# A hybrid decoder layer on one core: merge gates moved ahead, the recurrent branch later, top-256 taken in halves

**Profiler page.** One profiled execution on the slowest core, in us unless ns is written; L12 is line 12 of the kernel. 1 busy time (PEld: TensorE's weight loads), 2 busy tenths in 40 slices (PEclk: granted clock), 3 DMA queues, 4 the chain that ended last, 5 costly groups with the idle time before them and its releaser, 6 DMA issues.

```text
span 1882.8 us, 23167 instructions
## 1 busy us (share of the span) xinstructions
PE 1753.9 (93%) x9618; PEld 1496.4 (79%) x9618; DVE 1141.8 (61%) x1349; ACT 880.9 (47%) x979; POOL 119.3 (6%) x75
## 2 busy tenths in 40 slices
PE   7999889756999999999999899999999999996998
PEld 5998768645877877898799887888888788773998
DVE  4786646887871222232344477887887888884433
ACT  4443355444443434431133456775665666663332
POOL 0001003331420000000000000000000000000000
PEclk6999899887999999999999899999999999997999
DMA  7444433321553636456464578998998999994440
GB/s 229 126 123 123 126 92 90 90 67 67 149 151 98 204 103 187 126 156 251 137 163 134 160 265 285 366 367 295 341 341 288 342 337 348 342 306 130 114 118 29
DMA packets 386056, 365.51 MB, mean 194 GB/s; under 512 B 18404, under 2 KB 361620, under 8 KB 383832
## 3 DMA queue, kind: packets, MB, share of 16 engines
q1 hardware_dynamic: 381848, 345.07, 58.5%
q0 software_dynamic: 4096, 18.88, 2.8%
HBM read 353.19 MB, written 10.72 MB: 193 GB/s over the span
## 4 chain that ended last, share of the span: by engine, by line
PE 81%; DVE 11%; ACT 3%; DMA 3%; issue 2%; SPq 0%; POOL 0%; DVEq 0%; ACTq 0%
PE psum L1655 22%; PE psum L805 19%; PE psum L818 9%; PE psum L1642 7%; PE psum L880 6%; PE psum L767 2%; PE psum L1827 2%; PE psum L788 2%; PE psum L1849 2%; DMA arena<-in_w_br_attn 1%; PE psum L1824 1%; PE psum L873 1%; DVE weights_low L2247 1%; DVE arena L2397 1%; ACT weights_high L1939 1%
## 5 line engine op out<-in xcount | busy, mean ns | idle before, releaser
L1068 DVE TENSOR_TENSOR weights_low<-arena,weights_high 128x2048 fp32r<-128x2048 f32 x192 | 439.3, 2292 | 96.8 <-ACT weights_high L923 96.6
L1655 PE MATMUL psum<-input_high,weights_high 128*128 128x320 f32 x1264 | 407.9, 323 | 38.6 <-ACT arena L2004 24.9
L923 ACT ACTIVATE weights_high<-arena 128x2048 fp32r<-128x2048 f32 x192 | 367.5, 1915 | 107.2 <-PE psum L818 57.2
L1655 PE MATMUL psum<-input_low,weights_high 128*128 128x320 f32 x1264 | 396.1, 313 | 0.0
L1655 PE MATMUL psum<-input_high,weights_low 128*128 128x320 f32 x1264 | 395.5, 313 | 0.0
L1655 PEld LDWEIGHTS psum<-input_high,weights_high 128*128 128x128 f32 x1264 | 242.5, 192 | 53.9 <-ACT arena L2004 30.2
L1655 PEld LDWEIGHTS psum<-input_low,weights_high 128*128 128x128 f32 x1264 | 243.2, 192 | 1.0
L1655 PEld LDWEIGHTS psum<-input_high,weights_low 128*128 128x128 f32 x1264 | 242.7, 192 | 0.1
L2247 DVE TENSOR_TENSOR weights_low<-arena,weights_high 128x1024 fp32r<-128x1024 f32 x128 | 150.8, 1220 | 104.7 <-ACT weights_high L1939 104.6
L805 PE MATMUL psum<-weights_high,gathered_high 128*128 128x512 f32 x512 | 212.8, 416 | 1.3 <-DVE weights_low L1068 1.3
L1939 ACT ACTIVATE weights_high<-arena 128x1024 fp32r<-128x1024 f32 x162 | 162.0, 1050 | 95.0 <-PE psum L1655 59.8
(11 more groups left out here) (342 smaller groups left out, 2299.3 us busy)
## 6 DMA issues: line engine op xcount, KB each, us to landing
arena<-in_w SPq DMA_DIRECT2D x384, 512.0 KB, 5.6
arena<-in_w_in SPq DMA_DIRECT2D x64, 1024.0 KB, 5.5
arena<-in_w_out SPq DMA_DIRECT2D x16, 1024.0 KB, 5.9
arena<-in_w_ple_gate SPq DMA_DIRECT2D x16, 1024.0 KB, 7.2
arena<-in_w_br_rnn SPq DMA_DIRECT2D x8, 1024.0 KB, 5.3
arena<-in_w_br_attn SPq DMA_DIRECT2D x8, 1024.0 KB, 5.3
branch_spill<-arena SPq DMA_DIRECT2D x14, 320.0 KB, 6.5
arena<-branch_spill SPq DMA_DIRECT2D x1, 4480.0 KB, 16.6
```

The lines of the kernel that those rows point to most:

```text
L923: nc.scalar.activation(stage[m % STG][0][:], mslots[m % MRING], ACT.Identity).then_inc(s["high"], 1)
L1068: v.tensor_tensor(lo[:], mslots[m % MRING], hi[:].bitcast(F32), ALU.subtract).then_inc(s["split"], 1)
L1655: last = mm(acc[0:m, 0:T], x[:, P * k:P * k + m], y[:], start=(k == 0 and n == 0), stop=(k == KD - 1 and n == 2))
```

**Old kernel.**

| | before |
|---|---|
| median of 3 runs | 1892.11 us |
| the profiled execution's own time | 1884.58 us |
| its span | 1882.8 us |
| TensorE busy | 1753.9 us (93%) |
| VectorE busy | 1141.8 us (61%) |
| ScalarE busy | 880.9 us (47%) |
| GpSimd busy | 119.3 us (6%) |
| moved from and to memory outside | 365.51 MB, mean 194 GB/s |
| mean granted clock of TensorE | 0.960 of full speed |

**Task.**

```
h = rmsnorm(x, ln1)
xr, gr, q, k, v, qi, ki, wi, gm_r, gm_a = split(h @ w_in)     # 2048 -> 1024,1024,1024,256,256,512,64,8,2048,2048
q, k = rope(rmsnorm(q)), rope(rmsnorm(k));  qi, ki = rope(qi), rope(ki)
# attention: 8 indexer heads score the keys, the best 64 (prompt) or 256 (sample) are kept, then softmax over them
score = sum_h relu(qi_h . ki) * wi_h ;  keep = top_k(score) ;  attn = softmax(q . k[keep]) v[keep]
# recurrent branch: width-4 convolution, block-diagonal gates, a linear recurrence over the tokens
xc = conv4(xr);  r, i = sigmoid(xc @ w_a + b_a), sigmoid(xc @ w_x + b_x)
a = exp(-8 r softplus(-lam));  h_t = a_t h_(t-1) + sqrt(1 - a_t^2) i_t xc_t;  rnn = h_t * gelu(gr)
mixed = sigmoid(gm_r) * (rnn @ w_br_rnn) + sigmoid(gm_a) * (attn @ w_br_attn)
x = x + mixed @ w_out
x = x + moe(rmsnorm(x, ln2))                                   # 4 groups of 8 experts, top 1 group, top 2 experts
x = x + sigmoid(rmsnorm(x, ln3) @ w_ple_gate) * (p @ w_ple_proj)
```

**Patch.**

- The list of units is now: gma 0 to 15, gmr 0 to 11, the recurrent units, gmr 12 to 15; then, behind the last attention step, all attention projections, all recurrent projections, and the output. Before, the recurrent units came first and the recurrent projections were filled between attention steps as well.
- Between the prompt's selection and its attention 8 half units are filled in, not 10.
- What goes out and comes back is now 28 merge gates, before the branch projections are known. They are written through a ring of 8 tiles (the later place of the gelu gates), and come back in three transfers; the residual follows in a fourth.
- The rounds that find the 256th best score work on 128 partitions with 544 scores each, the two halves of a row side by side, where they worked on 64 partitions with 1088. Each half yields its own 256 best in order; one list reversed against the other, the larger of each pair, and the least of these, is the threshold.

```diff
@@ -144,31 +146,28 @@
     va, vb = load("v", 0), load("v", 1)
     unit("v", 0, [va, vb])
     unit("v", 1, [va, vb])
+    for j in range(KD):
+        unit("gma", j, [load("w_in", O_GMA + P * j, P)])
+    for j in range(KD - KEPT):
+        unit("gmr", j, [load("w_in", O_GMR + P * j, P)])
     for c in range(CR):
         unit("xr", c, [load("w_in", O_XR + P * c, P)])
         unit("gr", c, [load("w_in", O_GR + P * c, P)])
         if c:
             unit("ga", c - 1, [])
             unit("gx", c - 1, [])
-        if c == 3:
-
-            for j in range(2):
-                unit("gmr", j, [load("w_in", O_GMR + P * j, P)])
     unit("ga", CR - 1, [])
     unit("gx", CR - 1, [])
-    for j0 in range(0, KD, 4):
-        for j in range(j0 or 2, j0 + 4):
-            unit("gmr", j, [load("w_in", O_GMR + P * j, P)])
-        for j in range(j0, j0 + 4, 2):
-            n = load("w_br_rnn", P * j)
-            unit("brr", j, [n])
-            unit("brr", j + 1, [n])
-    for j in range(KD):
-        unit("gma", j, [load("w_in", O_GMA + P * j, P)])
+    for j in range(KD - KEPT, KD):
+        unit("gmr", j, [load("w_in", O_GMR + P * j, P)])
     for j in range(0, KD, 2):
         n = load("w_br_attn", P * j)
         unit("bra", j, [n])
         unit("bra", j + 1, [n])
+    for j in range(0, KD, 2):
+        n = load("w_br_rnn", P * j)
+        unit("brr", j, [n])
+        unit("brr", j + 1, [n])
     for j in range(KD):
         unit("out", j, [load("w_out", P * j)])
     return units, loads
@@ -183,12 +182,12 @@
 
 
 
-    first = next(i for i, u in enumerate(units) if u[0] == "xr")
+    first = next(i for i, u in enumerate(units) if u[0] == "gma")
     last = next(i for i, u in enumerate(units) if u[0] == "bra")
     fill, steps = [], []
     for n in range(first, last):
         fill.append(("split", n))
-        if units[n][0] not in ("brr", "ga", "gx"):
+        if units[n][0] not in ("ga", "gx"):
             fill.append(("half", n))
         fill.append(("unit", n))
 
@@ -214,7 +213,7 @@
     steps.append(("sc", 0))
     for part in range(3):
         steps.append(("ptk", part))
-    fill_in(10)
+    fill_in(8)
     rounds = iter(range(TOPK_S // 8))
 
...
@@ -356,7 +355,8 @@
     pool_steps = steps[steps.index(("sc", 0)):steps.index(("sel", 0))]
     on_pool = {t for what, i in pool_steps if what == "split" for t in split_before[i]}
     PER = 48
-    GSPILL = KD - 4
+    SPILLED = 2 * KD - KEPT
+    BACK = 22
 
     with ExitStack() as ctx:
...
@@ -447,7 +448,16 @@
         sq = arena[:, rope_at:rope_at + 2 * T].rearrange("p (b t) -> p b t", b=2)
         ropeb = arena[:, rope_at + 2 * T:rope_at + 4 * T].rearrange("p (b t) -> p b t", b=2)
         wiT = g_u[:, 0:T]
-        sgm = qiT
+        gate_ring, gates_kept = rnnT, qiT
+        gates_late = arena[:, kT_at:kT_at + (SPILLED - BACK) * T].rearrange("p (k t) -> p k t", k=SPILLED - BACK)
+
+        def gate(kind, i):
+
+            r = i if kind == "gma" else KD + i
+            if r < BACK:
+                return back[:, r, :]
+            return gates_late[:, r - BACK, :] if r < SPILLED else gates_kept[:, r - SPILLED, :]
+
         stT = take(CR * 32).rearrange("p (c s) -> p c s", c=CR)
         tail = take(CR * 36).rearrange("p (c s) -> p c s", c=CR)
@@ -466,6 +476,9 @@
         kxT = ktbuf.rearrange("p (b k) -> p b k", b=2)
         srelu = prob[:, 0:1024].rearrange("p (q k) -> p q k", q=2)
         work = ktbuf[:, 0:KEYS]
+        top_work = ktbuf[:, 0:HALF]
+        tops = ktbuf[:, KEYS:KEYS + TOPK_S]
+        tops_other = ktbuf[0:NS, KEYS + TOPK_S:KEYS + 2 * TOPK_S]
         eqb = ktbuf[:, KEYS:2 * KEYS]
         k_r = kraw.rearrange("p (g d) -> p g d", g=NPG)
@@ -1467,20 +1480,28 @@
                     router_loads(sp)
                 weight(n)
                 kind, j, _ = units[loads[n - 4][1]]
-                if j % 2 and (kind == "brr" or (kind == "gma" and j < GSPILL)):
+                r = {"gma": 0, "gmr": KD}.get(kind, SPILLED) + j - 1
+                if j % 2 and r < SPILLED:
 
                     for i in (j - 1, j):
                         sp.wait_ge(*freed(unit_at[(kind, i)]))
-                    r = (j if kind == "brr" else KD + j) - 1
                     sp.wait_ge(spill_out, 16 * (r // 2 + 1))
                     sp.dma_start(branch_spill[:, T * r:T * (r + 2)].rearrange("p (k t) -> p k t", k=2),
-                                 sgm[:, r % 4:r % 4 + 2, :]).then_inc(spill_out, 16)
+                                 gate_ring[:, r % CR:r % CR + 2, :]).then_inc(spill_out, 16)
+                spilled = branch_spill.rearrange("p (k t) -> p k t", k=SPILLED)
                 if loads[n][1] == first_bra + 1:
 
 
-                    sp.wait_ge(spill_out, 16 * ((KD + GSPILL) // 2 + 1))
+                    sp.wait_ge(spill_out, 16 * (SPILLED // 2 + 1))
                     sp.wait_ge(sa_vmm, NB)
-                    sp.dma_start(back, branch_spill.rearrange("p (k t) -> p k t", k=KD + GSPILL)).then_inc(spill_in, 16)
+                    sp.dma_start(back[:, 0:KD, :], spilled[:, 0:KD, :]).then_inc(spill_in, 16)
+                if loads[n][1] == first_bra + 5:
+                    sp.wait_ge(spill_in, 16)
+                    sp.dma_start(back[:, KD:BACK, :], spilled[:, KD:BACK, :]).then_inc(spill_in, 16)
+                    sp.wait_ge(spill_in, 32)
+                    sp.dma_start(gates_late, spilled[:, BACK:SPILLED, :]).then_inc(spill_in, 16)
+                if loads[n][1] == first_bra + 11:
+                    sp.wait_ge(spill_in, 48)
                     sp.dma_start(XT, x_spill.rearrange("p (k t) -> p k t", k=KD)).then_inc(spill_in, 16)
 
@@ -1859,13 +1880,14 @@
                 if what in todo:
                     todo[what](i)
 
-            pe.wait_ge(lru_done, CR)
             pe.wait_ge(sa_pT, NB)
-            for c in range(CR):
-                nc.tensor.transpose(bank(2 + c // 4)[0:36, P * (c % 4):P * (c % 4 + 1)], tail[:, c, :],
-                                    ident).then_inc(tail_mm, 1)
             pe.wait_ge(sa_out, NB)
             for u in range(first_bra, len(units)):
+                if u == first_brr:
+                    pe.wait_ge(lru_done, CR)
+                    for c in range(CR):
+                        nc.tensor.transpose(bank(2 + c // 4)[0:36, P * (c % 4):P * (c % 4 + 1)], tail[:, c, :],
+                                            ident).then_inc(tail_mm, 1)
                 unit(u)
                 if u >= first_out:
@@ -1954,7 +1976,7 @@
             def evac(u):
                 kind, i, _ = units[u]
                 acc = bank(u % 2)
-                if kind == "bra":
+                if kind == "brr":
                     act.wait_ge(mix_ready, i + 1)
                     input_high(i)
                 if kind in ("brr", "bra", "out"):
@@ -1996,7 +2018,7 @@
                         lru_root(i - 2)
                 elif kind == "gr":
                     if i == 0:
-                        act.wait_ge(spill_out, 16)
+                        act.wait_ge(spill_out, 16 * (SPILLED // 2 + 1))
                     nc.scalar.activation(rnnT[:, i, :], acc[:, 0:T], ACT.Gelu_apprx_tanh).then_inc(free, 1)
                 elif kind == "ga":
@@ -2016,10 +2038,13 @@
                     if i == CR - 1:
                         lru_root(CR - 1)
                 elif kind in ("gmr", "gma"):
-                    r = i if kind == "gmr" else KD + i
-                    if r >= 4:
-                        act.wait_ge(spill_out, 16 * (r // 2))
-                    nc.scalar.activation(sgm[:, i % 4, :], acc[:, 0:T], ACT.Sigmoid).then_inc(free, 1)
+                    r = i if kind == "gma" else KD + i
+                    if r < CR:
+                        act.wait_ge(spill_out, 16)
+                    elif r < SPILLED:
+                        act.wait_ge(spill_out, 16 * (r // 2 - CR // 2 + 2))
+                    out = gate_ring[:, r % CR, :] if r < SPILLED else gate(kind, i)
+                    nc.scalar.activation(out, acc[:, 0:T], ACT.Sigmoid).then_inc(free, 1)
 
             def highs(u):
...
@@ -2389,12 +2415,21 @@
                 v.tensor_tensor(score[0:NS, PAST:KEYS], score[0:NS, PAST:KEYS], C("nkb")[0:NS],
                                 ALU.add).then_inc(sc_read, 1)
                 dve.wait_ge(sc_read, 1)
-                link(v.tensor_copy(work[0:NS, :], score[0:NS, :]))
+                v.tensor_copy(top_work[0:NS, :], score[0:NS, 0:HALF])
+                link(v.tensor_copy(top_work[NS:P, :], score[0:NS, HALF:KEYS]))
 
             def tk(it):
-                link(v.max(small[0:NS, 24:32], work[0:NS, :]))
+
+                found = tops[:, 8 * it:8 * it + 8]
+                link(v.max(found, top_work))
                 if it < TOPK_S // 8 - 1:
-                    link(v.match_replace(work[0:NS, :], small[0:NS, 24:32], work[0:NS, :], FMIN))
+                    link(v.match_replace(top_work, found, top_work, FMIN))
+                    return
+
+
```

(43 more changed lines are left out.)

**Outcome.** Run time went down by 0.74%.

With the change the kernel takes 1875.62 us (median of 4 runs, 1874.77 to 1875.92), against 1890.14 us before (median of 4: the three runs above and one more): a ratio of 0.9926, 95% interval 0.991 to 0.9943. It is faster by 0.7%, 14.5 us where 54 were forecast.

The account below looks back on a forecast made before the run. TensorE was taken to bound the kernel almost everywhere, but held up where the change acts. About 50 us regained there, plus 24.9 us of early waits, less about 20 us: net about 54 us, giving 1838 us, range 1808 to 1872.

Parts of the forecast that it names:

- The jam: Between 350 and 450 us TensorE is held up by VectorE's crowded queue; about 50 of at most 60 us come back.
- the halved top-256 rounds: In the prompt's selection, halving the width of the MAX8 and MATCH_REPLACE8 rounds takes about 38 us off VectorE.
- A term counted twice: TensorE's 24.9 us of early waits for ScalarE's sigmoid on the recurrent gates, counted as saved beside the 50 us.
- The price in the sample attention: Recurrent operations between the sample attention's steps lose 3 us in each of six or seven batches, about 20 us.
- a chain with little slack: Sample attention: VectorE's row maximum, ScalarE's exponential and VectorE's scaling, with recurrent operations now standing in it.
- leave the early stretch, but most return later: The recurrent units' waits of 24.9 us go from early in the kernel; most come back between the sample attention's steps.
- The strongest way to the other side: Each of eight sample batches stalls 8.6 us: 69 us lost against 60 gained, ending near 1900 us; slower given 0.06.

**Why the prediction was too high in its gain.**

**Main cause.** The change emptied one hole of TensorE and dug another. Moving the recurrent branch out of the prompt's attention took 54.3 us of TensorE's idle time out (63.4 us between 200 and 500 us before, 9.1 between 200 and 450 after). Filling that branch into the sample attention put 48.6 us in (6.4 us between 500 and 850 us before, 55.0 between 450 and 800 after). The new idle time is mostly one wait, repeated: TensorE cannot go on until ScalarE has read the bank of a recurrent gate, and that read stands in ScalarE's queue behind the softmax exponential of the batch, two key copies and a weight tile. It cost 50.9 us: 45.5 in seven waits and 5.4 in one more. With only the gate units issued ahead of the logits and not behind them the kernel took 1821.09 us, 54.5 us less than the changed kernel, with one such wait (8.0 us) left.

**The jam and its worth: right in place, wrong in one cause.** The prediction said that TensorE is held up between 350 and 450 us (the jam), and that about 50 of at most 60 us would come back. They did: TensorE is busy for 50.00 us of 50 there after the change, at a granted clock of 1.00. It credited part of that to the halved top-256 rounds, 38 us off VectorE. The size was right (80.2 to 45.1 us), but no gain from it can be told: the kernel before with only the halved rounds took 1887.38 us against 1889.01, and the new order of units with the full rounds took 1878.24 us, a ratio to the kernel before of 0.9933, where the whole change has 0.9926. VectorE's high share in the jam, 37.7 to 45.0 us of each 50, was read as a full queue. But with the new order and the full rounds VectorE was busy for 40.6 and 43.0 us of each 50 in the same stretch, and TensorE for 49.5 and 48.3: a share as high holds nothing up once the recurrent branch is gone from there. What the trace shows in its place is a chain: at each of the three waits for the probability tile in the jam, that tile began 10.1 us behind the last of its own exponentials, with a recurrent channel's convolution and scan ahead of it in VectorE's queue. Most of the rounds only filled the time until ScalarE released the next recurrent step; with the halves alone VectorE waited 5.54 us there instead of 3.30. Two things besides are read from the trace, and no run varied them. Ahead of the longest of these waits (17.5 us) VectorE also worked from 373.47 to 384.44 us on the second half of the prompt's selection. And 4.5 of each 10.1 us went into two short writes that take 0.17 us each when GpSimd is idle (the last section).

**A term counted twice.** The prediction took 50 us for the jam and, beside it, the 24.9 us that TensorE waited for the recurrent gates early in the kernel before. The waits of TensorE between 350 and 450 us in the kernel before (total us, times, longest us) show that these overlap:

```profile
PE psum L1782 <- DVE arena L2428: 32.9, 3, 17.5
PE psum L1655 <- ACT arena L2004: 11.6, 3, 7.3
PE psum L1634 <- ACT arena L2004: 2.1, 1, 2.1
```

Together they are the 46.6 us of idle time that the prediction had already counted, so that of the 24.9 us 11.6 stand in the sum a second time, and only 13.3 us come on top. The sum counted once would have forecast a gain of about 43 us, still far above what was measured.

**The price in the sample attention: the step that failed.** The prediction put a price on the recurrent work between the steps of the sample attention: 3 us lost in each of six or seven batches, about 20 us. The trace gives 6.4 us of waiting in each of six batches (6.36 us before 590.95), 12.7 us in the eighth (5.39 and 7.26), and more behind each wait, where the granted clock is lower. TensorE's idle time in the stretch rose by 48.6 us, not 20. In the windows of the changed kernel the granted clock is 1.00 before the wait, 0.50 for the first products after it and 1.00 again behind them:

```profile
575.00:584.00 9.00, 9.00 (x34) 4.55 (x33) 1.39 (x2) 1.91 (x3) 0.31 (x1) 1.00 0.42 168
591.00:594.40 3.40, 3.40 (x13) 3.40 (x14) 0.51 (x2) 2.78 (x4) 0.00 (x0) 0.50 0.87 234
595.00:599.50 4.50, 4.50 (x33) 4.50 (x32) 3.52 (x5) 0.00 (x0) 0.00 (x0) 1.00 0.07 17
```

0.50 is the lower of TensorE's two levels, 1.2 GHz against 2.4. The 48 products behind the wait take 8.98 us (8.84 to 9.10 in the six batches), where they take 7.04 us with the gates ahead and no wait (chain that ended last, start us, us, what):

```profile
567.40 7.04 PE psum L1679 x48
```

So each of the six batches loses 6.4 + 1.9 = 8.3 us. The batches say the same: the row maximum of the second batch starts at 506.63 us and that of the eighth at 733.09, 37.7 us apart on average, and with the gates ahead of the logits a batch takes 29.6 us. The whole adds up too: between the two kernels these waits fall by 42.9 us (50.9 to 8.0), and six times 1.9 us of slow products is 11.4 us more, 54.3 us together, where 54.5 were measured.

**What misled it.** The figure of 3 us was a guess from "a chain with little slack", and it looked for the danger in that chain: recurrent work on VectorE delaying the row maximum and the scaling. TensorE's wait for the scaling is small (2.7 us in all). The danger was the other way round: the softmax chain delayed the recurrent gate's read, and TensorE's next unit needed the bank. The kernel before had the same kind of wait, 24.9 us in seven, longest 7.3 us, and the prediction wrote that these "leave the early stretch, but most return later", at a lower price. In hindsight the longest of them, 7.3 us, taken seven times (51 us), would have come close to the 50.9 us of waits.

**The strongest way to the other side was nearly there.** It was the case of a stall of 8.6 us in each of the eight batches, 69 us lost against the 60 us of the jam, ending near 1900 us. Losses of that size came, by the figures above six times 8.3 us and 12.7 us in the eighth batch, some 62 us. Yet the kernel is faster, because that case left out the waits on the gates before the jam, which left with the branch: 13.3 us beside the 60. By this estimate some 11 us are left, where 14.5 were measured.

**The eighth batch** holds two recurrent channels in a row ahead of its row scaling. In the chain of the changed kernel it lasts from the row maximum at 733.09 us to the transposes at 760.90, with a granted clock of 0.81 between 700 and 750 us. With the gates ahead of the logits it still lasts from 687.80 to 705.54 us. Spreading those two channels was not tried, so what it would give back stays open.

**What to carry to other kernels.**

Work that fills gaps is priced by where its result is read out. Before independent units are put between the steps of another chain, follow the buffer that the unit after next needs to the engine that frees it, and count what stands ahead of that read in that engine's queue: here a read of 0.55 us that came late stopped TensorE for 6.4 us in each of six batches, and the gates' place ahead of the logits was worth 54.5 us.

A high busy share beside a hole does not say that the busy engine is short of time: look whether the operation that is waited for stands behind work or behind a wait. If the engine idles just behind it (here 3.30 us, and 5.54 us once the filler was shorter), making the filler shorter buys idle time. A share as high beside a full engine says the same: with the new order and the full rounds VectorE was busy for 83.6 of 100 us, as in the jam (82.7), and TensorE idled for 2.2.

**What the runs showed of the hardware beyond that.**

Short operations of VectorE became long while GpSimd worked. In the kernel before, two of the recurrent branch's writes of 128x8 elements took 2.20 and 2.26 us at 421.00 and 423.23 us, while GpSimd made two weight parts of 128x1024 elements from 420.49 us on, 4.97 us together; at 261.81 and 262.02 us, with GpSimd idle, they took 0.17 us each. The same stands ahead of two other waits in the jam (at 351.09 and 391.48 us). In the prompt's attention, 12 of them took 18.6 us in all; after the change, in the sample attention, 16 took 2.8 us. The rows that show the coincidence (timelines of VectorE and of GpSimd, kernel before):

```profile
421.00 2.20 DVE L2479 TENSOR_SCALAR arena<-arena 128x8 f32<-128x8 f32 x1
423.23 2.26 DVE L2480 COPY arena<-arena 128x8 f32<-128x8 f32 x1
...
420.49 4.97 POOL L1529 TENSOR_TENSOR weights_low<-arena,weights_high 128x1024 fp32r<-128x1024 f32 x2 [12.19 <-ACT weights_high L1939]
```

The Trainium skill, "SBUF — State Buffer", section "SBUF: two separate sides", says that VectorE and GpSimd share a pair of ports as an exclusive lock: where a VectorE operation uses that pair, whichever of the two engines starts first holds it for its whole instruction, and the other fully blocks. The trace agrees in time: the second of the short writes ended at 425.49 us, and GpSimd's two operations at 425.46. These writes stand ahead of the tile that TensorE waited for, so part of the jam may be theirs; no run here varied it by itself.
